# Transposes of an older attention unit issued ahead of the logits of a new one

## The edit

On all three places the "T" groups of unit s-2 come first in their slot: in the order of the groups (which sets the PSUM bank of each), in ScalarE's copies and in TensorE's issues.

```diff
@@ transposes_plan
     for s in range(UNITS + 2):
         hd, t = divmod(s, TT)
+        if s >= 2:
+            order += [("T", s - 2, b) for b in range(len(halves(P * ((s - 2) % TT + 1))))]
         if s < UNITS and 1 <= t <= 4 and hd + 1 < 2 * NH:
             order.append(("P", hd + 1, t - 1))
         if s in MOD_UNITS:
             order.append(("M", MOD_UNITS.index(s)))
-        if s >= 2:
-            order += [("T", s - 2, b) for b in range(len(halves(P * ((s - 2) % TT + 1))))]
@@ ScalarE
             for s in range(UNITS + 2):
                 hd, t = divmod(s, TT)
+                if s >= 2:
+                    for b in range(len(halves(P * ((s - 2) % TT + 1)))):
+                        evac_group(("T", s - 2, b))
                 if s < UNITS and 1 <= t <= 4 and hd + 1 < 2 * NH:
                     evac_group(("P", hd + 1, t - 1))
                 if s in MOD_UNITS:
                     evac_group(("M", MOD_UNITS.index(s)))
                 if s == 11 * TT:
                     roots(1)
-                if s >= 2:
-                    for b in range(len(halves(P * ((s - 2) % TT + 1)))):
-                        evac_group(("T", s - 2, b))
                 if s < UNITS:
                     expo(s)
@@ TensorE
             for s in range(UNITS + 3):
                 hd, t = divmod(s, TT)
+                if 2 <= s < UNITS + 2:
+                    for b in range(len(halves(P * ((s - 2) % TT + 1)))):
+                        turn(("T", s - 2, b))
                 if s < UNITS:
                     logits(s)
                 if s < UNITS and 1 <= t <= 4 and hd + 1 < 2 * NH:
                     turn(("P", hd + 1, t - 1))
                 if s in MOD_UNITS:
                     turn(("M", MOD_UNITS.index(s)))
-                if 2 <= s < UNITS + 2:
-                    for b in range(len(halves(P * ((s - 2) % TT + 1)))):
-                        turn(("T", s - 2, b))
                 if s >= 3:
                     values(s - 3)
```

## What the kernel has to compute

```python
# fox heads (8)
logits = einsum('bqhd,bshd->bhqs', qb, k) * scale
logits = where(causal, logits + bias, -inf)
p = softmax(logits, axis=-1)
out = einsum('bhqs,bshd->bqhd', p, v)
# dsa heads (8): the same, over the keys that an indexer chose (at most 256)
```

## Baseline

| | us |
|---|---|
| median of 3 runs | 1659.89 |
| lowest, highest run | 1658.26, 1664.59 |
| profiled execution, its own time | 1660.7 |
| its span | 1659.0 |
| TensorE (PE) busy in the span | 1513.9 (91%) |
| VectorE (DVE) busy | 907.9 (55%) |
| ScalarE (ACT) busy | 506.8 (31%) |
| GpSimd (POOL) busy | 452.9 (27%) |

### One profiled run, no edit

How to read it: one execution, slowest core, us unless ns; L and a number is a source line. 1 busy time by engine, 2 the same in 40 slices (tenths; PEclk the granted TensorE clock), 3 DMA queues, 4 the chain that set the end, 5 groups by cost and what they waited for, 6 DMA issues and landing times.

```text
span 1659.0 us, 20922 instructions
## 1 busy us (share of the span) xinstructions
PE 1513.9 (91%) x7749; PEld 1285.1 (77%) x7749; DVE 907.9 (55%) x1599; ACT 506.8 (31%) x1044; POOL 452.9 (27%) x293
## 2 busy tenths in 40 slices
PE   0779989999799998898898899999999999999996
PEld 0778778887698887888686788888888888888885
DVE  4433879994534667544435226355265363562659
ACT  1433346632465665665423210100100001001003
POOL 0333302251111414260002243332432423323300
PEclk9989999999799999998799899999999999999998
DMA  7312212342104343221012121211211111112102
GB/s 259 105 45 83 77 64 90 115 140 84 45 2 151 105 152 116 67 75 51 1 39 65 50 77 40 62 39 38 63 51 38 51 47 54 40 35 63 51 0 102
DMA packets 93185, 117.38 MB, mean 71 GB/s; under 512 B 10133, under 2 KB 68629, under 8 KB 92089
## 3 DMA queue, kind: packets, MB, share of 16 engines
q1 hardware_dynamic: 93114, 116.44, 21.9%
HBM read 99.58 MB, written 16.84 MB: 70 GB/s over the span
## 4 chain that ended last, share of the span: by engine, by line
PE 78%; DVE 12%; ACT 3%; issue 3%; DMA 2%; SPq 1%; POOL 0%; DVEq 0%; ACTq 0%; POOLq 0%
PE PS L1438 20%; PE PS L1439 20%; PE PS L1440 20%; PE PS L1595 6%; PE PS L1565 4%; DVE gul L1403 2%; PE PS L1582 2%; PE PS L1583 2%; DVE tmp L1413 2%; DMA adar<-in_ada_w_dram 1%; PE PS L1581 1%; DVE O L1415 1%; DVE LP L1253 1%; DMA ada<-in_ada_w_dram 1%; PE PS L1627 1%
## 5 line engine op out<-in xcount | busy, mean ns | idle before, releaser
L1438 PE MATMUL PS<-yh,wf 128*128 128x512 f32 x704 | 276.2, 392 | 10.0 <-issue 7.1
L1439 PE MATMUL PS<-yl,wf 128*128 128x512 f32 x704 | 275.8, 392 | 0.0
L1440 PE MATMUL PS<-yh,wf 128*128 128x512 f32 x704 | 275.6, 392 | 0.0
L585 POOL CAST wf<-raw 128x1024 fp32r<-128x1024 f32 x66 | 75.7, 1146 | 588.6 <-PE PS L1440 543.7
L1398 DVE TENSOR_TENSOR gf<-PS,sil 128x512 f32<-128x512 f32 x44 | 30.4, 691 | 365.4 <-PE PS L1440 365.4
L587 POOL TENSOR_TENSOR wf<-raw,wf 128x1024 fp32r<-128x1024 f32 x66 | 167.9, 2545 | 5.4
L1438 PEld LDWEIGHTS PS<-yh,wf 128*128 128x128 f32 x704 | 133.4, 189 | 38.4 <-issue 10.6
L1440 PEld LDWEIGHTS PS<-yh,wf 128*128 128x128 f32 x704 | 133.3, 189 | 28.1
L1439 PEld LDWEIGHTS PS<-yl,wf 128*128 128x128 f32 x704 | 133.5, 190 | 27.6
L912 ACT ACTIVATE sil<-PS 128x512 f32<-128x512 f32 x44 | 26.3, 598 | 398.1 <-PE PS L1440 398.1
L1595 PE MATMUL PS<-Vn,PT 128*128 128x64 f32 x1152 | 146.1, 273 | 0.0
(11 more groups left out here) (245 smaller groups left out, 2863.8 us busy)
## 6 DMA issues: line engine op xcount, KB each, us to landing
adar<-in_ada_w_dram SPq DMA_DIRECT2D x32, 512.0 KB, 3.8
raw<-in_w_in_dram SPq DMA_DIRECT2D x24, 512.0 KB, 3.9
qkv_scratch<-stage SPq DMA_DIRECT2D x48, 256.0 KB, 2.0
raw<-in_w_gate_dram SPq DMA_DIRECT2D x22, 512.0 KB, 3.8
raw<-in_w_up_dram SPq DMA_DIRECT2D x22, 512.0 KB, 3.9
raw<-in_w_down_dram SPq DMA_DIRECT2D x22, 512.0 KB, 3.3
ada<-in_ada_w_dram SPq DMA_DIRECT2D x8, 1024.0 KB, 7.2
xs<-in_x_dram SPq DMA_DIRECT2D x8, 512.0 KB, 5.4
```

The source lines that it names most:

```text
L585: pool.tensor_copy(hi, src).then_inc(w_hi, inc)
L1438: pe.matmul(dst, left[0], right[0], start=first, stop=False)
L1439: pe.matmul(dst, left[0], right[1], start=False, stop=False)
L1440: return pe.matmul(dst, left[1], right[0], start=False, stop=last)
```

## Forecast, written ahead of the run

The prediction took TensorE to bound attention, with gains limited to part of its 32 us idle there. Stalls of 14 us less a 5 us credit gave +9 us, so 1669 us, range 1656 to 1682.

## On the chip

Slower: a run takes 0.68% more time than it did.

| | before | changed |
|---|---|---|
| median, us | 1662.46 (5 runs) | 1672.08 (5 runs) |
| lowest, highest | 1658.26, 1664.59 | 1668.62, 1677.46 |
| ratio, 95% interval | | 1.0068, 1.0041 to 1.0096 |
| span of the profiled execution | 1659.0 | 1670.3 |
| first logits to last values of the attention heads | 368.7 | 380.0 |

The kernel is slower by 0.7%. The last row is read from the two timelines: the stretch of the attention heads, from the first logits of head 0 to the end of head 15, grew by 11.3 us, which is the whole difference of the two spans. Outside it both profiled executions took 1290.3 us. The mean granted clock of TensorE was 0.965 before and 0.964 after.

A forecast was written before the change was run, and what follows sets the result against it.

The forecast's parts named there:

- TensorE sets the pace, and only order changes: Attention: TensorE busy 157.9 of 175.0 us and 176.1 of 191.0; work is only reordered, so gains come from 32 us idle.
- A stall of 0.9 to 1.0 us ahead of the transposes of unit 4, in 15 heads, 14 us: Transposes of unit 4, due at 499.57 in the fox head, wait for their exponential until about 500.5; 14 us in all.
- The T group's copy delays the key copy by 0.48 us: ScalarE: the T group's copy, now first, delays the key copy begun at 497.12, so unit 4's exponential ends about 500.5.
- Transposes of the kernel before wait 5.5 us for ScalarE's copies: Attention's second part: P groups between transposes in two shared PSUM banks make transposes wait 5.5 us for ScalarE's copies.
- A credit of 5 us for copies that run under the logits: Attention: with T groups first, ScalarE's copies run while the logits are made, winning about 5 us in all.
- The sum: Whole kernel: 14 us of stalls less 5 us of credit gives +9 us, so 1669 us.
- The way to the other side: Attention: earlier copies end waits, existing stalls absorb lost slack; up to 10 us won, about 1650 us; 0.12 for over 0.5% faster.

## Review

### Why the prediction came out as it did

The median rose from 1662.46 to 1672.08 us. The main cause is two stalls of TensorE in each head that prepares the next one. In a head where nothing else is waited for, TensorE stood still for 0.75 us ahead of the transposes of unit 3 (slot 5) and for 0.67 us ahead of those of unit 4 (slot 6), 1.42 us where there had been 0.46 us of idle time. Over the 13 heads that show them these two stalls come to 20.0 us. With only these two slots put back in the old order the kernel took 1662.45 us, against 1660.59 us of the kernel before in the same series, a ratio of 1.0007 (0.9993 to 1.0020). And with the low half of the keys moved behind the bias add, so that the exponentials of units 3 and 4 come early, the changed order took 1649.80 us and the old order 1651.11 us: with the chain shortened, the change costs nothing that can be measured.

- **TensorE sets the pace, and only order changes.** Right. Its busy time in the whole execution was 1513.9 us before and 1514.4 after; attention grew by 11.3 us, all of the difference of the spans. The Trainium skill, Perfetto Trace Analysis, Identifying the Most-Contended Engine, says that matmul busy time is a poor measure of how near TensorE is to its limit, because the instructions are pipelined. The traces fit this so far as busy time is no fixed measure of the same work: an undisturbed head of the same instructions shows 20.86, 20.56 and 20.17 us busy in three kernels.
- **A stall of 0.9 to 1.0 us ahead of the transposes of unit 4, in 15 heads, 14 us.** The mechanism was right (they come due one logits block sooner, and the serial chain of P group, key copy, low half, bias add and exponential in slots 3 and 4 leaves no slack), the sum was not. The stall of unit 4 measured 0.67 us in the six undisturbed fox heads, 1.02 to 1.35 us in heads 8 to 12 and 0.41 us in heads 13 and 14. A second one, of 0.74 or 0.75 us ahead of the transposes of unit 3 in the same 13 heads, was missed. The exponential of unit 3 gives 0.46 us of it. In head 3 of the changed kernel the transposes were due at 498.07, the exponential ended at 498.30, and transposes that wait for nothing else start 0.23 us after that end, as those of unit 4 did (501.58 and 501.81). The other 0.29 us is a PSUM bank: in the new order these transposes take the bank of unit 2's, whose copy (0.46 us) ScalarE can only make behind the exponential. Together the two stalls come to 20.0 us where 14 were forecast.
- **The T group's copy delays the key copy by 0.48 us.** About right: the key copy begins 0.36 us behind it, as the two overlap. With slot 4 also in the old order, the stall that hangs on this copy (0.55 us, what is left when only slots 5 and 6 are put back) went, and one of 0.62 us for a bank came in its place.
- **Transposes of the kernel before wait 5.5 us for ScalarE's copies.** Partly misread. The profile puts the eight waits down to a copy, but five of them, 3.3 us together, ended 0.10 us after VectorE's low half. In these lines of the kernel before, from head 8, the copy ended at 610.31, the low half at 610.65, and the transposes began at 610.75:

```profile
609.83 0.48 ACT L835 COPY PT<-PS 128x384 f32<-128x384 f32 x1
609.96 0.69 DVE L1273 TENSOR_TENSOR KB<-PS,KA 128x512 fp32r<-128x512 f32 x1 [0.15 <-ACT KA L823]
...
610.75 0.63 PE L1565 MATMUL PS<-ident,LP 128*128 128x128 f32 x4 [0.54 <-ACT PT L835]
```

- **A credit of 5 us for copies that run under the logits.** Too small by nearly half. Apart from the two stalls, TensorE's idle time in the attention heads fell from 32.9 to 23.6 us, by about 9.2 us. An undisturbed head lost its 0.46 us of old idle time and took 0.30 us less busy time for the same matmuls. Elsewhere busy time grew, above all in heads 0 and 11 (2.5 and 1.3 us, with the granted clock at 0.67 and 0.82 where it had been 0.72 and 0.87), so that over all heads it is 0.5 us up.
- **The sum.** +9 us was forecast, +9.6 us is what the medians show and +11.3 us the attention heads of the profiled executions: 20.0 of new stalls, less 9.2, and 0.5 of busy time. Cost and credit were too small by 6.0 and 4.2 us; that the two misses nearly cancel is luck. By heads: six undisturbed fox heads at 0.64 to 0.67 us each, 3.9 us; heads 5 and 10, where VectorE or a DMA holds things up, 1.58 and 1.36 us; head 11, 1.42 us, nearly all of it busy time at the lower clock; the other seven together 3.0 us, the last one, without P groups, -0.1 us.
- **The way to the other side**, waits vanish while the lost slack is absorbed, 1650 us. It did not happen with this chain, but it is what the kernel does once the chain is shorter: 1649.80 us, most of which is the shortening itself (1651.11 us without the change).

Three things stay open. With the chain shortened, the changed order wins 0.8 to 1.1 us in each undisturbed fox head, 5.5 us in six, and yet only 1.3 us in all, because other heads lose: head 5 took 29.32 against 26.67 us (granted clock 0.88 against 0.94), head 10 22.07 against 20.36 us, head 11 24.84 against 23.10 us (0.86 against 1.00). In head 5 of the changed kernel the transposes stood still for 6.45 us, where before the logits had stood still for 3.98 us. That a waiting transpose holds back the logits behind it does not explain the longer head: with slots 4 to 6 in the old order the logits came first again, waited 5.53 us, and head 5 still took 28.89 us, against 27.57 us before. One reading fits and was not tested. VectorE could start on the DMA's data 13.1 us (before) and 13.4 us (changed) after the start of its last instruction on such data, at the end of head 4. That instruction follows a bias add, and so logits which the change puts behind one more group of transposes; the data would then come later against TensorE's work.

The second is how level the kernel with slots 5 and 6 put back really is. Its undisturbed heads gained 0.15 us each and head 11 1.84 us, at a granted clock of 0.93 in place of 0.87, while heads 5 and 10 lost 1.5 and 1.6 us, about as in the changed kernel. So the two slots carry the stalls, and a part of the change's loss outside them was balanced by other gains.

The third is why the kernel took 1667.57 us with slot 4 in the old order as well, though its undisturbed heads were the shorter ones (20.97 against 21.17 us). Between the two profiled executions the idle time of the heads was the same, 36.4 us, and busy time grew by 8.8 us, with a granted clock of 0.86 and 0.90 in heads 9 and 12 where it had been 1.00; what lowered the clock is not shown.

### What to carry to other kernels

Before a consumer is put ahead of independent work on an engine that works in order, take from the trace, for each slot of the pattern and not for the average, when its input is done and when it would come due; the slots with extra work on the other engines decide. The Trainium skill, Perfetto Trace Analysis, Optimizing Tensor Performance, Matmuls, advises to rotate groups through PSUM banks so that copies overlap the next group; with two banks, as here, a new order of issue is also a new pairing of banks, so ask of each group whose copy it will now wait for (0.29 us here for unit 2's copy, 1.30 us for the low half of the keys in another order). Check the engine that the profile names for a wait against the times: where it had long been done, another one ended the wait. And look at the chain itself first: with two 0.69 us instructions of each head moved behind the bias add, the old order came out 0.5% and the new order 0.7% faster than the kernel before, where the reordering alone lost 0.7%.

### What the runs showed of the hardware

The same instructions of a head took 20.86, 20.56 and 20.17 us of TensorE's busy time at a granted clock of 1.00 in all three, so busy time can't be held as a constant in such a sum; taking it so hid 0.3 us a head. The last two have the same order of TensorE's work and differ in its stalls, 1.42 us and none. Transposes behind a stall show longer than the same ones in a full pipeline (those of unit 3 0.66 us against 0.61, those of unit 4 0.74 against 0.72), which is a small part of it. No run took the rest apart.

Transposes that waited only for an exponential began 0.23 to 0.24 us after the end of its row in each of the 12 such waits of the changed kernel; those that waited for VectorE's low half began 0.10 us after its end (610.65 and 610.75), those that waited for ScalarE's copy 0.05 us after (498.77 and 498.82).

After a long wait TensorE was slower for a while. In head 5 of the kernel before it stood still for 3.98 us; over the next 5.65 us the granted clock was at the lower of its two levels (0.50, 1.2 GHz), and then back at the upper one (1.00, 2.4 GHz). A 128x512 matmul on the high half of the keys (L1582) showed 0.63 us in the first stretch and 0.39 us in the second.

```profile
541.41:547.06 5.65, 5.65 (x21) 5.08 (x21) 3.92 (x7) 3.48 (x9) 2.44 (x3) 0.50 0.46 120
547.06:554.42 7.36, 7.36 (x57) 6.88 (x55) 5.67 (x10) 5.18 (x12) 7.20 (x9) 1.00 0.16 57
```
